# Six block-product groups instead of five in each column pair of the down projections

## What was changed

The number of groups in a pair goes from 5 to 6, so the plain halves go from 34 to 32. The groups stand every four halves instead of every five: before halves 10, 14, ... 30 in the first pair, and 7, 11, ... 27 in the second. The ring places at both seams are dealt anew, the loads of the second pair's first group are issued without a wait for halves used, and VectorE waits there for the third half of the pair before it writes the sums. In the last group product 2 comes before product 1, and the load of the last half of the second pair waits for the first of them. In the first pair the halves after the last group are also the closing ones (`join_end`); in the second pair one half stands between the last group and the last four (`join_second`).

```diff
-DP, DK0 = 5, 8
+DP, DK0 = 6, 8
-DGROUP = ((10, 15, 20, 25, 30), (8, 13, 18, 23, 28))
-RORDER = (6, 4, 2, 3, 0, 1, 7, 5)
-HORDER = (0, 1, 4, 2, 5, 6, 3, 7, 8, 9, 10)
-HPLACE = {5: 4, 8: 5, 11: 6, 14: 3, 16: 7, 19: 8, 23: 9, 27: 10}
+DGROUP = ((10, 14, 18, 22, 26, 30), (7, 11, 15, 19, 23, 27))
+RORDER = (6, 4, 5, 0, 1, 2, 3, 7)
+HORDER = (0, 1, 5, 2, 6, 7, 3, 8, 9, 4, 10)
+HPLACE = {5: 5, 8: 6, 11: 7, 15: 3, 16: 8, 19: 9, 22: 4, 24: 10}
...
-            if i and p < 2:
-                return 4 + p
-            if i and p >= DL - 2:
-                return (7, 5)[p - DL + 2]
+            if i:
+                return (2, 3, 4)[p] if p < 3 else 7 if p == DL - 1 else (p + 1) % 4
             return (p - 2) % 4
...
                 def sums(i, s):
-                    if s == 0:
-                        sp.wait_ge(w_used, b + DL * i + (2 if i else 4))
+                    if s == 0 and not i:
+                        sp.wait_ge(w_used, b + 4)
...
-                        if i == 1 and n == 0:
+                        if i == 1 and n == 2:
                             sp.wait_ge(d_done, 7 * DP * (2 * f + 1))
-                        if i == 1 and n == DL - 2:
-                            sp.wait_ge(d_done, 7 * DP * (2 * f + 2) - 4)
                         if i == 1 and n == DL - 1:
-                            sp.wait_ge(d_done, 7 * DP * (2 * f + 2) - 2)
-                        if n == (6 if i else 8):
+                            sp.wait_ge(d_done, 7 * DP * (2 * f + 2) - 6)
+                        if n == (3 if i else 8):
                             sums(i, 0)
...
             def down_first_product(f, i):
-                act.wait_ge(d_done, 7 * (DP * (2 * f + i + 1) - 1) + 1)
+                act.wait_ge(d_done, 7 * (DP * (2 * f + i + 1) - 1) + 2)
...
                 if s:                                   # VectorE, block sums
                     dve.wait_ge(d_done, 7 * q)
+                elif i:
+                    dve.wait_ge(w_used, (D2 if f else D1) + DL + 3)
...
-                add(D_U[1], ps[6], D_U[0], 2)
+                add(D_U[1], ps[6], D_U[0], 3)
...
+                        if n == DGROUP[i][-1] + 2 + i:  # VectorE, down
+                            down_combine(f, i)
                         if n == DGROUP[i][0] - 2:
                             down_block_sums(f, i, 0)
-                        if n + 1 in DGROUP[i]:
-                            if n + 1 > DGROUP[i][0]:
-                                down_block_sums(f, i, DGROUP[i].index(n + 1))
-                                down_block_lo(f, i, DGROUP[i].index(n + 1))
-                            elif i:
-                                down_block_lo(f, i, 0)
-                        if n == DGROUP[i][-1] + 2:
-                            down_combine(f, i)
+                        if i and n == DGROUP[i][0] - 1:
+                            down_block_lo(f, i, 0)
+                            down_sum_lo(f, i, 0)
                         lo(b + DL * i + n)
-                        if i == 0 and n + 1 == DGROUP[0][0]:
-                            down_block_lo(f, 0, 0)
-                        if n + 1 in DGROUP[i]:
+                        if not i and n == DGROUP[i][0] - 1:
+                            down_block_lo(f, i, 0)
+                            down_sum_lo(f, i, 0)
+                        if n + 1 in DGROUP[i][1:]:
+                            down_block_sums(f, i, DGROUP[i].index(n + 1))
+                            down_block_lo(f, i, DGROUP[i].index(n + 1))
                             down_sum_lo(f, i, DGROUP[i].index(n + 1))
...
-                for n in (1, 6, 2, 7, 5, 4, 3) if s == DP - 1 else (1, 2, 5, 3, 6, 7, 4):
+                for n in (2, 1, 6, 7, 5, 4, 3) if s == DP - 1 else (1, 2, 5, 3, 6, 7, 4):
...
-                def join(i):
-                    h = DGROUP[i][-1]
-                    down_products(f, d, i, DP - 1)
-                    if i == 0:
-                        pe.wait_ge(h_lo, FTILES * f + FTILES)
-                    pe.wait_ge(lo_ready, b + DL * i + h + 2)
+                def join_end():
+                    i, h = 0, DGROUP[0][-1]
+                    down_products(f, d, i, DP - 1)
+                    pe.wait_ge(h_lo, FTILES * f + FTILES)
+                    pe.wait_ge(lo_ready, b + h + 2)
                     for n in range(2):
                         for t in range(TOK):
                             pe.wait_ge(d_post, 8 * (2 * f + i) + (2, 5, 7, 8)[2 * n + t])
                             for g in (h, h + 1):
-                                ins = wide(b + DL * i + g, n, t, DORDER[g], hT_hi, hT_lo, skip=True)
+                                ins = wide(b + g, n, t, DORDER[g], hT_hi, hT_lo, stop=g == DL - 1, skip=True)
                                 if n and t:
                                     ins.then_inc(w_used, 1)
+                        if n == 0:
+                            ins.then_inc(y_done, 1)
+
+                def join_second():
+                    h = DGROUP[1][-1]
+                    down_products(f, d, 1, DP - 1)
+                    pe.wait_ge(lo_ready, b + DL + h + 1)
+                    for n in range(2):
+                        for t in range(TOK):
+                            pe.wait_ge(d_post, 8 * (2 * f + 1) + (2, 5, 7, 8)[2 * n + t])
+                            ins = wide(b + DL + h, n, t, DORDER[h], hT_hi, hT_lo, skip=True)
+                    ins.then_inc(w_used, 1)
...
-                join(0)
-                wide_end(b, DORDER, hT_hi, hT_lo)
+                join_end()
...
-                join(1)
+                join_second()
```

More of the change, by code:

```diff
@@ L76, in slot @@
             return ((g - b + 4) % RING if b == U1 else
-                    RORDER[g - b] if g < b + 8 else (6, 4, 7, 5, 0, 1, 2, 3)[g - b - 8])
+                    RORDER[g - b] if g < b + 8 else (6, 4, 5, 0, 7, 1, 2, 3)[g - b - 8])
         if d <= g < d + 2 * DL:
@@ L153, in build @@
     dS_hi = at("dS_hi", 156, [P, 3, DP, P], f32r)
-    dSf = at("dSf", 163.5, [P, 3, DP, P])
-    dS_lo = at("dS_lo", 163.5, [P, 3, DP, P], f32r)
+    dSf = at("dSf", 165, [P, 3, DP, P])
+    dS_lo = at("dS_lo", 165, [P, 3, DP, P], f32r)
     DU = [[at(f"DU{i}{n}", kib, [P, NT]) for n, kib in enumerate(kibs)]
-          for i, kibs in enumerate(((152, 154, 172, 174), (172, 174, 176, 178)))]
+          for i, kibs in enumerate(((152, 154, 174, 30), (174, 176, 178, 156)))]
     x = at("x", 184, [P, TOK, D])
@@ L301, in sums @@
                         elif q == 1:
-                            sp.wait_ge(w_used, b + 12)
+                            sp.wait_ge(w_used, b + 13)
                         if col == B11:
@@ L768, in down @@
                             hidden_out(f, FTILES - 1)
-                        first = i == 0 and n + 1 == DGROUP[0][0]
-                        if n + 1 in DGROUP[i] and not first:
-                            down_block_hi(f, i, DGROUP[i].index(n + 1))
-                        if n == DGROUP[i][-1] + 2:
[L773 to L776, removed]
-                        if n + 1 in DGROUP[i]:
+                        if n == DGROUP[i][-1] + 2 + i:
+                            down_first_product(f, i)
+                        if i and n == DGROUP[i][0] - 2:
+                            down_block_hi(f, i, 0)
+                        if i and n == DGROUP[i][0] - 1:
+                            down_sum_hi(f, i, 0)
+                        hi(b + DL * i + n)
+                        if not i and n == DGROUP[i][0] - 1:
+                            down_block_hi(f, i, 0)
+                            down_sum_hi(f, i, 0)
+                        if n + 1 in DGROUP[i][1:]:
+                            down_block_hi(f, i, DGROUP[i].index(n + 1))
                             down_sum_hi(f, i, DGROUP[i].index(n + 1))
@@ L1281, in down @@
                             hidden_lo(f, 2)
+                        if n == DGROUP[i][-1] + 2 + i:
+                            down_combine(f, i)
                         if n == DGROUP[i][0] - 2:
                             down_block_sums(f, i, 0)
-                        if n + 1 in DGROUP[i]:
-                            if n + 1 > DGROUP[i][0]:
-                                down_block_sums(f, i, DGROUP[i].index(n + 1))
-                                down_block_lo(f, i, DGROUP[i].index(n + 1))
-                            elif i:
-                                down_block_lo(f, i, 0)
-                        if n == DGROUP[i][-1] + 2:
-                            down_combine(f, i)
-                        lo(b + DL * i + n)
-                        if i == 0 and n + 1 == DGROUP[0][0]:
-                            down_block_lo(f, 0, 0)
-                        if n + 1 in DGROUP[i]:
+                        if i and n == DGROUP[i][0] - 1:
+                            down_block_lo(f, i, 0)
+                            down_sum_lo(f, i, 0)
+                        lo(b + DL * i + n)
+                        if not i and n == DGROUP[i][0] - 1:
```

(6 more changed lines are left out.)

## What the kernel has to compute

```python
def swiglu(h, w_gate, w_up, w_down):
    return (jax.nn.silu(h @ w_gate) * (h @ w_up)) @ w_down
# D_MODEL = 2048, SEQ = 256, D_FF = 5632, all float32
h = swiglu(rmsnorm(x, ffn1_pre_g), ffn1_w_gate, ffn1_w_up, ffn1_w_down)
x = x + 0.5 * rmsnorm(h, ffn1_post_g)
...                       # the token mixer, with projections w_in and w_out
h = swiglu(rmsnorm(x, ffn2_pre_g), ffn2_w_gate, ffn2_w_up, ffn2_w_down)
x = x + 0.5 * rmsnorm(h, ffn2_post_g)
```

## The kernel as it stood

| | before |
|---|---|
| median of 3 runs | 1767.25 us |
| profiled execution, its own time | 1766.58 us |
| its span | 1764.8 us |
| TensorE (PE) busy | 1752.6 us, 99% |
| VectorE (DVE) busy | 1451.4 us, 82% |
| ScalarE (ACT) busy | 960.2 us, 54% |
| mean DMA rate | 196 GB/s |
| granted TensorE clock, mean | 0.999 |

### One profiled run, no edit

How to read it: one execution, slowest core, us unless ns; L and a number is a source line. 1 busy time by engine, 2 the same in 40 slices (tenths; PEclk the granted TensorE clock), 3 DMA queues, 4 the chain that set the end, 5 groups by cost and what they waited for, 6 DMA issues and landing times.

```text
span 1764.8 us, 20124 instructions
## 1 busy us (share of the span) xinstructions
PE 1752.6 (99%) x8012; PEld 1454.9 (82%) x8012; DVE 1451.4 (82%) x1439; ACT 960.2 (54%) x1027; POOL 148.4 (8%) x185
## 2 busy tenths in 40 slices
PE   9999999999999999999999999999999999999998
PEld 7888888888888888888888887888888888888886
DVE  6999999999887767755856558999999999987666
ACT  5655555555555445744444447555555555564543
POOL 0011111111000000260001000111111111000000
PEclk9999999999999999999999999999999999999999
DMA  8566666666566655765554655666666666565664
GB/s 287 185 204 201 200 200 203 201 206 202 179 211 197 205 196 194 223 184 167 162 149 139 213 175 189 203 198 200 205 208 194 201 205 206 186 199 191 206 203 154
DMA packets 155774, 345.36 MB, mean 196 GB/s; under 512 B 10569, under 2 KB 11153, under 8 KB 155297
## 3 DMA queue, kind: packets, MB, share of 16 engines
q1 hardware_dynamic: 154832, 339.79, 61.8%
q0 software_dynamic: 736, 4.26, 0.7%
q10 hardware_dynamic: 112, 0.03, 0.0%
HBM read 341.94 MB, written 2.10 MB: 195 GB/s over the span
## 4 chain that ended last, share of the span: by engine, by line
PE 96%; DMA 1%; DVE 1%; ACT 1%; issue 0%; SPq 0%; DVEq 0%; POOLq 0%; POOL 0%
PE ps L1477 22%; PE ps L1479 22%; PE ps L1478 22%; PE ps L1712 7%; PE ps L1713 7%; PE ps L1714 7%; PE ps L1786 2%; PE ps L1788 2%; PE ps L1789 2%; PE ps L1647 1%; PE ps L1890 1%; DMA raw<-in_ffn_w_down_dram 0%; DMA raw<-in_ffn_w_gate_dram 0%; PE ps L1573 0%; PE ps L1496 0%
## 5 line engine op out<-in xcount | busy, mean ns | idle before, releaser
L892 DVE TENSOR_TENSOR wlo<-raw,whi 128x1024 fp32r<-128x1024 f32 x440 | 541.3, 1249 | 159.6 <-ACT whi L491 158.3
L491 ACT ACTIVATE whi<-raw 128x1024 fp32r<-128x1024 f32 x440 | 456.2, 1056 | 270.2 <-DMA raw<-in_ffn_w_down_dram 152.4
L1477 PE MATMUL ps<-whi,xT_hi 128*128 128x512 f32 x1080 | 426.2, 395 | 0.7 <-DVE wlo L892 0.5
L1479 PE MATMUL ps<-whi,xT_lo 128*128 128x512 f32 x1080 | 421.0, 390 | 0.0
L1478 PE MATMUL ps<-wlo,xT_hi 128*128 128x512 f32 x1080 | 420.5, 389 | 0.0
L1477 PE MATMUL ps<-whi,hT_hi 128*128 128x512 f32 x672 | 261.9, 390 | 0.0
L1479 PE MATMUL ps<-whi,hT_lo 128*128 128x512 f32 x672 | 261.5, 389 | 0.0
L1478 PE MATMUL ps<-wlo,hT_hi 128*128 128x512 f32 x672 | 261.4, 389 | 0.0
L1477 PEld LDWEIGHTS ps<-whi,xT_hi 128*128 128x128 f32 x1080 | 202.8, 188 | 44.0 <-DVE wlo L892 1.3
L1479 PEld LDWEIGHTS ps<-whi,xT_lo 128*128 128x128 f32 x1080 | 202.7, 188 | 42.7
L1478 PEld LDWEIGHTS ps<-wlo,xT_hi 128*128 128x128 f32 x1080 | 203.0, 188 | 40.2
(11 more groups left out here) (214 smaller groups left out, 2523.6 us busy)
## 6 DMA issues: line engine op xcount, KB each, us to landing
raw<-in_ffn_w_down_dram SPq DMA_DIRECT2D x136, 512.0 KB, 3.8
raw<-in_ffn_w_gate_dram SPq DMA_DIRECT2D x96, 512.0 KB, 3.7
raw<-in_ffn_w_up_dram SPq DMA_DIRECT2D x96, 512.0 KB, 3.7
raw<-in_w_in_dram SPq DMA_DIRECT2D x80, 512.0 KB, 3.7
srawB<-in_ffn_w_gate_dram SPq DMA_DIRECT2D x40, 512.0 KB, 4.8
srawB<-in_ffn_w_up_dram SPq DMA_DIRECT2D x40, 512.0 KB, 4.9
srawA<-in_ffn_w_gate_dram SPq DMA_DIRECT2D x40, 512.0 KB, 4.5
srawA<-in_ffn_w_up_dram SPq DMA_DIRECT2D x40, 512.0 KB, 4.6
```

Source lines behind the costliest of these rows:

```text
L491: nc.scalar.activation(hi_of(g), raw_of(g), ACT.Copy).then_inc(hi_ready, 1)
L892: V.tensor_tensor(lo_of(g), raw_of(g), hi_of(g).bitcast(f32), ALU.subtract).then_inc(lo_ready, 1)
L1477: mm(bank, a_hi, w_hi, start=start, stop=False, skip_group_check=skip)
L1479: return mm(bank, a_lo, w_hi, start=False, stop=stop, skip_group_check=skip)
```

## A guess before measuring

PE was taken as the bound: 1767.25 us, less 2.7 for saved matmuls, plus 5.4 for seam waits and 0.3 for closer groups, gave 1770.2, lowered to 1769.3 us; range 1764.7 to 1772.5.

## Measured

Run time stayed within half a per cent, up by 0.28%.

| | before | after |
|---|---|---|
| median | 1767.3 us (7 runs, 1766.76 to 1768.15) | 1771.63 us (7 runs, 1770.21 to 1774.96) |
| ratio, 95% interval | | 1.0028 (1.0019 to 1.0038) |
| span of the profiled execution | 1764.8 us | 1770.3 us (its own time 1772.07 us) |
| PE matmuls | 8012 | 8000 |
| granted TensorE clock, mean | 0.999 | 0.999 |

A forecast was written before the change was run, and what follows sets the result against it.

The forecast's parts named there:

- The bound: Whole kernel: PE bounds it and seldom waits, so fewer matmuls shorten the run and every new wait lengthens it.
- The saving: Four more groups over two pairs and two projections save 12 matmuls at 0.227 us each, 2.7 us.
- The middle seam: Between the pairs: additions, low parts and gain products free banks 0 and 1 late; PE waits about 1.0 us.
- Half 6 of the second pair: At that pair's first group: sums await the third half, half 6's low part comes late; PE waits about 1.0 us.
- The second join: After the second pair's last group: one half instead of two, so PE waits about 0.7 us for the additions.
- Groups every four halves: In both pairs: the chain from a group's load to its low parts has hardly a margin, 0.3 us.
- The total: Whole kernel: terms sum to 1770.2 us, lowered to 1769.3 us since each wait may be half as long.

## Review

### Why the prediction was right about the direction and short on the size

The main cause of the 4.3 us is that TensorE (PE) now waits for VectorE at three places near the seams of each down projection: for the gain products between the two column pairs (0.6 us), for the low part of half 6 of the second pair (1.1 us), and for the eight additions behind the second pair's last group (1.7 and 2.25 us in the two projections). Together that is 7.4 us in the trace, against 2.7 us that twelve matmuls fewer save. The largest of the three comes from the program order: the change puts the additions behind the low part of half 29, which waits for a load.

The evidence is the kernel with these places mended. With product 1 first in the last group, half 6 of the second pair ahead of the first group's low parts, and two halves in the second join, the six-group kernel took 1768.04 us beside 1766.68 us for the kernel before. With the second pair's additions also put ahead of half 29 it took 1765.68 us beside 1767.02 us. The change as made took 1771.63 us beside 1767.3 us.

- **The bound.** The prediction had PE as the bound, so that each matmul fewer shortens the run and each new wait lengthens it. Right: PE is busy for 99% of the span in both kernels, the new waits less the saving give 5.25 us, and the spans differ by 5.5 us.
- **The saving, 2.7 us.** Right. 8000 matmuls in place of 8012, at a pace of 0.227 us; a group and four halves take 15.64 us when nothing holds them, which is 69 matmuls at that pace.
- **The middle seam, put at 1.0 us a projection.** The prediction let the gain products between the pairs come late, behind the additions and two low parts on VectorE. The mechanism was right, the term too large: 0.6 us. I added the shown durations. Instructions that follow one another on VectorE overlap a little: the two low parts occupied 2.26 us (587.18 to 589.44) where 2.35 is shown, the two gain products ended 1.28 us after the first began where I took 1.4, and the additions made way 7.1 us after the group and not at 7.4. The Trainium skill (Perfetto Trace Analysis, Optimizing Scalar/DVE Operations) says that the write-acknowledgement part of an instruction overlaps with the next one. The trace agrees in that an overlap is there, about 0.09 us for each instruction; what it consists of the trace does not show. With product 1 put first again, this wait fell to 0.2 us in both projections.
- **Half 6 of the second pair, put at 1.0 us a projection.** Right: 1.1 us in both projections. VectorE's sums for the pair's first group wait for the third half, and the group's low parts stand ahead of a half that PE wants sooner. With that half's low part moved ahead of the group's, the wait was gone and the profiled span fell by 2.6 us; the median fell by 0.8 us, less than the runs of the change differ among themselves.
- **The second join, put at 0.7 us a projection.** Behind the last group of the second pair, PE waits for the additions to free the accumulation banks. This is the step that missed: it cost 1.7 and 2.25 us. I took the start of the additions from the products alone (2.3 us after the group's start, in line with the 1.6 us before the change and the later place of product 1); in the first pairs of the changed kernel they did begin at 2.31 us. In the second pairs they began at 3.4 and 4.0 us, since the program has them behind the low part of half 29, and that half's data came late: its high part began only 1.2 and 1.7 us after the group's start, on the landing of its load. Before the change the additions stood behind the low parts of the two halves next to the group, both done by then; in the second pair the change puts a third one in front of them, and ScalarE's copy of product 1 behind the same half's high part. The Trainium skill (PSUM — Partial Sum Buffer, Engine vs sequencer instructions) calls the queues of ScalarE, VectorE and GpSimd strict FIFO. The trace agrees, with 2.16 us that VectorE sat idle in front of that low part in the kernel with the other three edits, while the products that the additions need were done. With the additions and that copy put ahead of it they began at 1.63 us, and that kernel took 1.3 us less than the kernel before, where with the three edits alone it took 1.4 us more. The two were moved together, so how much each of them held the additions is not separated; in the traces the low part ended last.
- **Groups every four halves, put at 0.3 us.** A little too small: 0.6 us in the trace of the change. From the landing of a group's loads to the end of its low parts pass 7.0 us, and loads of a group took 4.0 to 6.9 us to land in the first projection. Six groups every four halves are thus not what made the kernel slower: with all four edits they stay, and the kernel is no slower than the one before (ratio 0.9993, 0.9984 to 1.0002). An attempt to show the same from the other side, five groups with the seams of the change, took 1848.09 us through long waits of its own making, and settles nothing.
- **The total.** The sum of the terms was 1770.2 us, and the prediction lowered it to 1769.3 us because waits that are small differences of larger times might be half as long. One was (0.6 for 1.0 us); the one I had read wrongly was 2.4 and 3.2 times as long. The measured 1771.63 us lies 2.3 us above the forecast and within the range up to 1772.5 us. The ratio of 1.0028 lies in the class of more than 0.2% slower, to which I gave a chance of 0.34, and not within 0.2%, to which I gave 0.60.

Single edits moved the median little (1771.4 us with product 1 first, 1770.21 us with half 6 earlier, 1771.53 us with two halves in the second join, each beside 1766.68 us), all three together lowered it by 3.0 us, and the fourth by 2.7 us more. The part of this that the traces bear out: the join waits for half 29's load, so that PE, when it comes there sooner, waits longer (3.0 us for 2.25 us with product 1 first). Another part is scatter: with only the second join changed, PE waited 1.6 us at a group of the first pair, 150 us ahead of anything that edit moves, and not at all there in the trace of the change. How much of the rest is such scatter was not separated.

### What to carry to other kernels

When the plain work between two groups gets shorter, write down for each in-order engine what stands ahead of the instruction that the bottleneck wants next, and what that in turn waits for: here 5.1 us of additions needed no load, and stood behind a low part that did. Where a kernel has no idle time on its bottleneck, a saving of 0.15% has to be bought with the order on all engines worked out anew at each seam; the same six groups came out at +4.3 us or, with the order at the seams changed, at -1.3 us, which is not clear of no change. Take away several waits in a row before judging one of them, since the next one can swallow what the first gives back.

### What the runs showed of the hardware that I had not expected

The scatter followed the order too. The kernel before ran within 1.9 us (15 runs) and 2.2 us (28 runs) and the change within 4.8 us (7 runs); with the first three edits it was 3.5 us (11 runs), and with the additions ahead of half 29 it was 1.6 us (11 runs). That agrees with work on the path that waits for a load of varying length, but it was not measured by itself. A load of 512 KB for a group took 4.0 to 6.9 us to land in the first projection of the changed kernel, and 3.8 to 5.6 us in that of the kernel before; the mean DMA rate over the span was 195 and 196 GB/s. In the kernel with five groups and the changed seams, the granted clock was 0.50 from 607 to 612 us, behind 8.2 us in which PE had waited.
